# Two attention groups on one core: the first pair's keys moved between its queries, turned values spread, weight loads issued later

**Trace summary.** How to read it: one execution, slowest core, us unless ns; L and a number is a source line. 1 busy time by engine, 2 the same in 40 slices (tenths; PEclk the granted TensorE clock), 3 DMA queues, 4 the chain that set the end, 5 groups by cost and what they waited for, 6 DMA issues and landing times.

```text
span 1185.0 us, 22407 instructions
## 1 busy us (share of the span) xinstructions
PE 1142.2 (96%) x8682; PEld 1087.9 (92%) x8682; DVE 716.2 (60%) x1418; ACT 454.0 (38%) x1237; POOL 2.6 (0%) x5
## 2 busy tenths in 40 slices
PE   7989999999999999999999999999999999999998
PEld 6989999999989988899998999999999999888998
DVE  6646666566457477754583755656654946866433
ACT  7324334343344344521242343443434434453113
POOL 0000000000000000000000000000000000000000
PEclk9989999999999999999999999999999999999999
DMA  6711120211122021141322102112021312205203
GB/s 201 246 54 33 41 64 24 54 32 46 41 63 53 21 60 50 54 164 36 144 72 67 54 24 59 33 44 61 24 59 38 71 32 51 60 1 180 71 3 142
DMA packets 123576, 77.83 MB, mean 66 GB/s; under 512 B 42304, under 2 KB 116032, under 8 KB 123472
## 3 DMA queue, kind: packets, MB, share of 16 engines
q1 hardware_dynamic: 122608, 75.08, 21.9%
q10 hardware_dynamic: 864, 1.32, 0.4%
HBM read 49.82 MB, written 12.71 MB: 53 GB/s over the span
## 4 chain that ended last, share of the span: by engine, by line
PE 85%; DVE 7%; ACT 3%; issue 3%; DMA 1%; SPq 1%; DVEq 0%; ACTq 0%
PE psum L886 40%; PE psum L874 20%; PE psum L951 5%; PE psum L968 5%; PE psum L939 3%; PE psum L942 3%; PE psum L1000 2%; PE psum L1065 1%; DVE mix L1410 1%; PE psum L1037 1%; PE psum L1012 1%; PE psum L1030 1%; DVE UL L1420 1%; DVE WL L1463 1%; ACT P_late L1297 1%
## 5 line engine op out<-in xcount | busy, mean ns | idle before, releaser
L886 PE MATMUL psum<-UH,WH 128*128 128x384 f32 (+2 forms) x1632 | 530.0, 325 | 7.0 <-DVE UL L1420 4.1
L886 PE MATMUL psum<-UL,WH 128*128 128x384 f32 (+2 forms) x1632 | 524.4, 321 | 0.0
L874 PE MATMUL psum<-UH,WL 128*128 128x384 f32 (+2 forms) x1632 | 518.7, 321 | 1.3 <-DVE WL L1463 1.3
L886 PEld LDWEIGHTS psum<-UH,WH 128*128 128x128 f32 x1632 | 308.2, 189 | 10.8 <-DVE UL L1420 5.5
L874 PEld LDWEIGHTS psum<-UH,WL 128*128 128x128 f32 x1632 | 308.4, 189 | 1.9 <-DVE WL L1463 1.9
L886 PEld LDWEIGHTS psum<-UL,WH 128*128 128x128 f32 x1632 | 308.6, 189 | 0.3
L1283 ACT ACTIVATE PT<-psum 128x512 f32<-128x512 f32 (+5 forms) x260 | 112.6, 487 | 68.3 <-PE psum L951 67.3
L1544 DVE TENSOR_TENSOR_SCAN X<-X,stick 16x16 f32<-16x16 f32 (+5 forms) x144 | 100.8, 739 | 48.9 <-ACT X L1274 48.9
L1274 ACT ACTIVATE X<-psum 128x264 f32<-128x264 f32 (+9 forms) x240 | 92.1, 443 | 18.1 <-DVE rest_T L1562 11.0
L951 PE MATMUL psum<-ident,X 128*128 128x128 f32 x576 | 82.8, 279 | 11.1 <-ACT Vn L1237 7.4
L1547 DVE TENSOR_TENSOR_SCAN X<-X 128x352 f32<-128x352 f32 (+4 forms) x96 | 85.8, 941 | 12.8 <-ACT X L1274 12.6
(11 more groups left out here) (181 smaller groups left out, 1149.3 us busy)
## 6 DMA issues: line engine op xcount, KB each, us to landing
w_raw<-in_w_in SPq DMA_DIRECT2D x36, 512.0 KB, 4.1
h_spill<-X SPq DMA_DIRECT2D x16, 520.0 KB, 6.2
X<-h_spill SPq DMA_DIRECT2D x16, 520.0 KB, 5.4
w_raw<-in_w_in SPq DMA_DIRECT2D x32, 256.0 KB, 3.7
q_swap<-qk_even SPq DMA_DIRECT2D x64, 64.0 KB, 2.1
q_swap<-qk_odd SPq DMA_DIRECT2D x64, 64.0 KB, 2.1
w_raw<-in_w_out SPq DMA_DIRECT2D x16, 256.0 KB, 2.9
w_raw<-in_w_out SPq DMA_DIRECT2D x32, 128.0 KB, 3.2
```

Of the source, the lines that this page charges most:

```text
L874: return pe.matmul(out_columns, WL[:, j % 2, k, :], UH[:, k, uses], start=False, stop=(k == KT - 1))
L886: pe.matmul(out_columns, WH[:, j % 2, k, :], u[:, k, uses], start=(k == 0 and u is UH), stop=False)
```

**Starting point.**

| measure | value |
|---|---|
| time, median of 3 runs | 1185.5 us (1184.78 to 1186.62) |
| profiled execution, own time | 1186.79 us |
| profiled execution, span | 1185.0 us |
| mean granted TensorE clock | 0.994 |
| TensorE matmuls busy | 1142.2 us (96%) |
| TensorE weight loads busy | 1087.9 us (92%) |
| VectorE busy | 716.2 us (60%) |
| ScalarE busy | 454.0 us (38%) |
| chain that ended last, by engine | PE 85%, DVE 7%, ACT 3%, issue 3%, DMA 1%, SPq 1% |

**Computes.**

```python
def hybrid_layer(h, pos, norm_g, w_in, w_out, sinks):
    u = rmsnorm(h, norm_g)
    proj = jnp.einsum('bld,de->ble', u, w_in)          # 1024 -> 3328
    sb_q, sb_k, sb_v, sb_g, sw_q, sw_k, sw_v, sw_g = jnp.split(proj, splits, axis=-1)
    sb_o = stick_breaking_attention(sb_q, sb_k, sb_v)   # 8 heads of 64
    sb_o = sb_o * jax.nn.silu(sb_g)
    sw_o = sliding_window_gqa(rope(sw_q, pos), rope(sw_k, pos), sw_v, sinks)
    sw_o = sw_o * jax.nn.silu(sw_g)
    return h + jnp.einsum('ble,ed->bld', jnp.concatenate([sb_o, sw_o], axis=-1), w_out)

# stick breaking, for a block of 128 queries (the first block has the 16 meta queries)
z = jnp.einsum('bqhd,bkhd->bhqk', qf[:, q_start:nk], kf[:, :nk])
log_beta = jax.nn.log_sigmoid(z)
log_1m = jnp.where(causal, log_beta - z, 0.0)
tail = lax.cumsum(log_1m, axis=3, reverse=True) - log_1m
a = jnp.where(causal, jnp.exp(log_beta + tail), 0.0)
out = jnp.einsum('bhqk,bkhd->bqhd', a, vf[:, :nk])
```

**Modification.** Three parts, all in the order of steps. In the first pair the list was q0 q1 q2 k0 k1 k2 with the first scores right behind k0; it is now q0 q1 k0 q2 k1 k2, with the scores of block 0 behind q2 and those of block 1 behind k1. The turned values of all pairs, all behind q0 and q1 before, now stand behind q0, ahead of q1 and behind q2; the window group's five go from 3 and 2 to 2, 2 and 1 around a projection. SyncE no longer issues a weight load at its `split_w` step but ahead of the next projection step, so `q_swap` steps that stand between go first.

```diff
@@ sb_unit
         q[0].append(("turn_v", p, 0))
         if p == 0:
             q[0] += [("q_swap", 0, b) for b in range(Q_RING)]
-            k[0] += stick_scores(0, 0, 0) + stick_scores(0, 1, 0) + [("R", 0, 0)]
+            q[2] += stick_scores(0, 0, 0)
+            k[1] += stick_scores(0, 1, 0) + [("R", 0, 0)]
             k[2].append(("AV_rest", 0, 0))
-        q[1] += [("turn_v", p, 1), ("turn_v", p, 2)]
+            queries_keys = [q[0], q[1], k[0], q[2], k[1], k[2]]
+        q[1].insert(0, ("turn_v", p, 1))
+        q[2].append(("turn_v", p, 2))
         if p == 0:
             if first:
-                return [start_steps(lambda kind, p: {"v": v, "g": g}[kind])] + q + k
+                return [start_steps(lambda kind, p: {"v": v, "g": g}[kind])] + queries_keys
...
-            return [start] + q + k
+            return [start] + queries_keys
@@ swa_fill
-        tasks[3] += [("turn_sv", 0), ("turn_sv", 1), ("turn_sv", 2)]
-        tasks[4] += [("turn_sv", 3), ("turn_sv", 4)]
+        tasks[3] += [("turn_sv", 0), ("turn_sv", 1)]
+        tasks[4] = [("turn_sv", 2), ("turn_sv", 3)] + tasks[4] + [("turn_sv", 4)]
@@ SyncE's walk over the steps
+                split = []
                 for step in LAYER_STEPS[l]:
+                    if step[0] == "proj":
+                        for j in split:
+                            load(j + 2)
+                            if l == 0 and j == 1:
+                                for i in range(KT):
+                                    spill(i)
+                            if j == IN_TILES + 1:
+                                reload()
+                        split = []
                     if step[0] == "split_w" and step[1] + 2 < TILES and step[2:] != ("high",):
-                        load(step[1] + 2)
-                        if l == 0 and step[1] == 1:
-                            for i in range(KT):
-                                spill(i)
-                        if step[1] == IN_TILES + 1:
-                            reload()
+                        split.append(step[1])
```

**Forecast.** TensorE was taken to bound the kernel, with only its waits and slow clock to regain: 5.5 + 4.9 + 7 + 2.9 = 20.3 us, less about 2.5 for new waits, gives 1185.5 - 17.8 = 1167.7 us; predicted 1168, range 1162 to 1176.

**Outcome.** New time over old: 0.9825, so faster.

The changed kernel takes 1164.38 us (median of 4 runs, 1163.81 to 1165.11) against 1185.14 us before on the same chip: a ratio of 0.9825, 95% interval 0.9808 to 0.9842, or 20.8 us less. In a later comparison it took 1164.66 us against 1187.09 us, a ratio of 0.9812 (0.9788 to 0.9836), 22.4 us less.

The account below looks back on a forecast made before the run.

Parts of the forecast that it names:

- the third value part: Turned attention weights wait 7.4 us, six times 1.2, for ScalarE's copy directly ahead; spreading the copies saves 5.5 us.
- the window group: Waits of 1.0, 0.9 and 0.7 us at this group's turned values; spreading them saves 1.5 of 2.6 us.
- the allowance for new waits: About 2.5 us set against the savings: first value matmul, first turned weights closer to block 1's scores, later weight loads.
- The first scores: In each layer they wait behind k0 for the keys, 4.8 and 0.7 us in all; q2 between saves 5.5 us.
- The clock behind that wait: Granted clock drops to 0.50 and 0.83 after the first score's gap; full clock saves 3.2 and 1.7, together 4.9 us.
- The query swap: Issued behind a weight load waiting for VectorE, it holds TensorE 2.9 us in two places; issued first, saves 2.9 us.

**Why the prediction was right, and where terms were off.**

**The cause.** TensorE was the limit, and the change took idle time out of it and, with it, time at a low clock. In the spans of the two traces (1185.0 and 1162.6 us) the idle time of TensorE fell from 42.8 to 28.6 us and its busy time from 1142.2 to 1134.0 us, for the same matmuls. Moving the keys between the first pair's queries, made alone in the kernel before, took 9.7 us off (6.2 to 13.3); spreading the turned values alone 10.7 us (7.6 to 13.8), of which 7.8 us show as waits in the trace; issuing the weight loads later alone 2.3 us (0.4 to 4.0). All together took off 20.8 us in one comparison and 22.4 us in another. The forecast was 17.8 us less. The way, the mechanisms and the range held; of its terms the third value part was too small, and the window group and the allowance for new waits were too large.

**The first scores (5.5 us, right).** The score behind the first key chunk waited 2.4 us per layer, since ScalarE and VectorE had just begun to make the keys' two parts. With another projection between them the wait is gone, and so is the 0.7 us of the next score. What took its place is 0.2 us per layer, of the first value matmul.

**The clock behind that wait (4.9 us, right, in part by luck).** After 2.38 us of idle time in the kernel before, the granted clock fell to 0.50, which is 1.2 of 2.4 GHz, for 6.5 us, and a matmul of 384 columns followed the last after 0.32 us where it is 0.17 to 0.18 us at full clock. With that gap filled by 13 useless matmuls per layer the clock stayed at 1.00 and the kernel became 4.9 us faster (3.2 to 6.5), though it did more. The page "TensorE: Matmul & The Clock Gate" of the Trainium skill, under "Part 1: The HAM clock gate", tells that the array has these two rates and that activity is what releases the lower one; the trace agrees, with the granted clock at 0.50 from 66 to 72.5 us, at 0.99 in the stretch behind it, and at 1.00 throughout where the gap was filled. With the score put back behind the first keys in the changed kernel, the same wait of 2.4 us cost 1.7 us of clock in each layer, and the span was 8.2 us longer. In the trace with the turned values spread alone it cost 3.4 us in each layer. So the wait's price is itself and 1.7 to 3.4 us more, 3.4 to 6.8 us of clock for both layers. The forecast read 4.9 us off a single execution that had one of each kind; that it came so near is in part luck.

**The third value part (5.5 of 7.4 us, too small).** The prediction left 1.9 us of these waits, because the part still stands just ahead of the next turned weights. All 7.4 us went. TensorE in the kernel after shows why (start us, us, what):

```profile
181.42 0.27 PE L913 MATMUL psum<-ident,dvT 128*32 128x128 f32 x1
181.62 1.31 PE L976 MATMUL psum<-PT,Vn 112*64 112x128 f32 x20
182.77 0.26 PE L989 MATMUL psum<-rest_T,Vn 128*64 128x32 f32 x4
182.96 1.09 PE L959 MATMUL psum<-ident,X 128*128 128x128 f32 x8
```

and ScalarE beside it, whose last row is the copy of the third part:

```profile
181.62 0.38 ACT L1191 ACTIVATE qk_even<-psum 64x256 fp32r<-64x256 f32 x1 [1.55 <-PE psum L882]
182.01 0.38 ACT L1192 ACTIVATE qk_even<-psum 64x256 fp32r<-64x256 f32 x1
182.41 0.27 ACT L1245 ACTIVATE Vn<-psum 32x128 f32<-32x128 f32 x1
```

From the turned part at 181.42 to the first turned weights at 182.96 us there are 1.5 us of value matmuls, and the copy ends at 182.68 us, 0.3 us before them. Before, ScalarE still had two copies of queries (0.48 us each) and one of values (0.60 us) ahead of the 0.25 us copy, no value matmuls stood between, and TensorE stood for 1.24 us. Here the distance in matmul time and the copies ahead could have been added up from the profile; they were only allowed for.

**The window group (1.5 of 2.6 us, too large).** Two of the three waits went, but the one for the last part grew from 0.9 to 2.2 us, so only 0.4 us was saved. That part stayed where it was, behind a projection and straight ahead of the turned weights that use its bank. So the place still waits for ScalarE: before in three pieces (0.3, 0.5 and 0.4 us in the first layer), after in one of 1.1 us. ScalarE in the kernel after:

```profile
328.07 0.49 ACT L1223 ACTIVATE dvT<-psum 128x384 f32<-128x384 f32 x1 [3.42 <-PE psum L882]
328.59 0.27 ACT L1263 ACTIVATE Vn<-psum 64x128 f32<-64x128 f32 x1
328.87 0.44 ACT L1266 ACTIVATE Vn<-psum 16x64 f32<-16x64 f32 x2
```

and TensorE beside it:

```profile
328.09 0.27 PE L959 MATMUL psum<-ident,X 128*128 128x128 f32 x1
329.45 0.30 PE L959 MATMUL psum<-ident,X 128*128 128x128 f32 x1 [1.09 <-ACT Vn L1266]
```

ScalarE first copies the projection that has just ended (0.49 us) and only then the turned part, in three pieces (0.27 and 0.44 us). The same page of the Trainium skill says, under "Architectural detail: the array is 16× 32×32, not 1× 128×128", that ScalarE takes its work strictly in order; here each copy starts only behind the one before, and TensorE waits 1.09 us.

**The query swap (2.9 us, right).** It sat behind a weight load that waited for VectorE. With the loads alone issued later, no wait for a swap was left and the kernel took 2.3 us less (0.4 to 4.0). With the first pair's order alone the waits for the swap fell to 1.9 us, so 1.0 of the 2.9 us would have come without the later loads.

**The allowance for new waits (2.5 us, too large).** New were 0.4 us at the first value matmul. The turned weights that wait for a scan took 2.5 us where they took 1.8, but this row read anything from 1.3 to 2.5 us in the traces of this study and 2.2 us in a later execution of the changed kernel, so its 0.7 us need not be the change's. The later weight loads added no wait of TensorE. Against 2.5 us there stand 0.4 to 1.1 us, and the turned values gave 7.8 us (7.4 + 0.4) where 7 were forecast. The two make up 2.2 to 2.9 of the 3.0 us between the 17.8 us forecast and the 20.8 us measured (18.7 to 22.8).

**What to carry to other kernels.**

Where TensorE is busy 96% of the span, price each of its waits by its own length and then look at the granted clock behind it: here 2.4 us of idle time cost 4.1 to 5.8 us. Look for the step that comes straight behind the one that makes its input, and put one chunk of independent matmuls between; where the consumer shares a bank with a copy, add up the matmul time and the copies that ScalarE still has ahead of it. On a queue that is issued in order, put the transfers that wait for nothing ahead of the one that waits for an engine.

**What was not expected of the hardware.**

- Useless work made the kernel faster: 26 matmuls more, 4.9 us less (3.2 to 6.5).
- What the clock took behind the same wait of 2.4 us differed from execution to execution. It was 1.7 us or about 3.4 us in the traces of this study: by ten-microsecond stretches 0.83 alone (score put back, both layers), 0.84 and 0.82 (turned values alone, both layers). The kernel before had 3.4 us in its first layer and 1.7 in its second, the one with the loads alone the reverse. On one chip the kernel before spread from 1183.73 us at a mean clock of 0.997 to 1193.05 us at 0.989, the changed one only from 1163.73 to 1166.52 us. That the spread comes from these waits fits the clocks, but the executions at its ends have no trace.
- Shorter waits can do it too. In a later execution of the changed kernel the clock fell once near the end, behind a wait of 1.39 us, with the gaps filled behind 1.43 us, and with the first pair's order alone behind 1.52 us; the same waits left it at full in other executions. What decides it wasn't settled here.
- A low clock at the start cost little: the profile before had 0.83 from 10 to 20 us and the one after 1.00, and the work ahead of the first scores ended 0.5 us apart, at about 63.6 and 63.1 us. TensorE was busy for only 7.79 of those ten microseconds in the kernel before, waiting for VectorE and the inputs.
